# A decoder layer on eight cores: layer norms that apply mean and weight beside the root, a last store in two parts, and first loads put in order

### What does this kernel compute?

```python
z = x @ w_in                                   # split into the inputs of the two mixers
y_a = b_gate * causal_depthwise_conv(c_gate * u, conv_w)
ki = layer_norm(ki, idx_k_norm_g, idx_k_norm_b)   # index keys
y_b = dsa_sparse_attention(q, k, v, qi, ki, wi)   # each query keeps 256 keys by index score
mix = sum_branch(sigmoid(gate) * (y_br @ w_branch)) @ w_o
h = layer_norm(ALPHA * x + mix, ln1_g, ln1_b)
ff = square(relu(h @ w_up)) @ w_down
out = layer_norm(ALPHA * h + ff, ln2_g, ln2_b)

def layer_norm(x, g, b):
    mu = mean(x); xc = x - mu; var = mean(xc * xc)
    return xc * rsqrt(var + 1e-5) * g + b
```

### What was edited?

In the norms one VectorE instruction computes (x - mean) * weight while GpSimd computes the root; the scaled mean is gone. The first norm then multiplies by the root on ScalarE, in place, and adds the bias on GpSimd. The second norm multiplies by the root and adds the bias in one VectorE instruction for each half of the columns, with a store for each half; ScalarE has no part in it. The loads of x and of h into the residual's buffer wait for the new VectorE instruction instead of ScalarE's. The eight constants and the four index-query weights are issued only after two of the four pieces of the first x have landed. The planner's table of parts and durations is changed to match.

```diff
 parts_of (the planner's table)
     elif kind == "wo":
-        part("dve", 2.8, [("pe", u), ("sp", ("xr", t)), ("act", ("ln", t - 2))], ...)
+        part("dve", 4.1, [("pe", u), ("sp", ("xr", t)), ("sp", ("load", "lnp1")), ("sp", ("lh", t - 3)), ("act", ("nb", t - 3)), ("act", ("ln", t - 2))] + all_on("dve", ym_all()), ...)
     elif kind == "l3":
-        part("dve", 2.45, [("act", ("l2", u[1])), ("sp", ("load", "lnp2"))])
+        part("dve", 1.3, [("pool", ("l2", u[1])), ("dve", ("down", u[1] // 4, u[1] % 4))])
...
 act_program
         elif kind == "ln":
-            nc.scalar.activation(out=k.nn[t % 3], in_=k.xr[t % 3], func=AF.Identity, bias=mv[:, 4:5], scale=mv[:, 2:3]).then_inc(*done.on(u))
+            act.wait_ge(*pool.at(("rstd1", t)))
+            act.wait_ge(*dve.at(("hg", t)))
+            nc.scalar.activation(out=k.nn[t % 3], in_=k.nn[t % 3], func=AF.Identity, scale=k.mv[t % 2][:, 2:3]).then_inc(*done.on(u))
-        elif kind == "l2":
-            nc.scalar.activation(out=k.nn[t % 3], in_=k.xr[t % 3], func=AF.Identity, bias=mv[:, 4:5], scale=mv[:, 2:3]).then_inc(*done.on(u))
...
 dve_program
-    def scaled_mean(mv, name, t):
...
         elif kind == "wo":
             residual(t, "1", 2.0 * ALPHA, u, k.xr_in[t % 3].at(("in", t)))
+            stats(k.xr[t % 3], k.st[t % 2], k.mv[t % 2], "1", t)
             v.wait_ge(*k.w_in_s["lnp1"].at("in"))
+            v.wait_ge(*k.h_out[t % 3].at(("out", t - 3)))
+            v.wait_ge(*act.at(("nb", t - 3)))
+            v.wait_ge(*done.all(ym_all()))
+            v.wait_ge(*done.now())
+            nc.vector.scalar_tensor_tensor(out=k.nn[t % 3], in0=k.xr[t % 3], scalar=k.mv[t % 2][:, 0:1], in1=k.lng, op0=ALU.subtract,
+                                           op1=ALU.mult).then_inc(*done.on(("hg", t)))
...
         elif kind == "l3":
-            nc.vector.tensor_tensor(out=ot, in0=ot, in1=k.lng, op=ALU.mult).then_inc(*done.on(("og", t)))
-            v.wait_ge(*done.now())
-            nc.vector.tensor_tensor(out=ot, in0=ot, in1=k.lnb, op=ALU.add).then_inc(*done.on(("ob", t)))
+            ot, mv = k.nn[t % 3], k.mv[t % 2]
+            v.wait_ge(*pool.at(("rstd2", t)))
+            v.wait_ge(*done.at(("og", t)))
+            for half in range(2):
+                part = ot[:, half * 512:(half + 1) * 512]
+                nc.vector.scalar_tensor_tensor(out=part, in0=part, scalar=mv[:, 2:3], in1=k.lnb[:, half * 512:(half + 1) * 512], op0=ALU.mult,
+                                               op1=ALU.add).then_inc(*done.on(("ob", t, half)))
...
 pool_program
         elif u == ("load", "w_qi"):
+            for piece in range(2):
+                p.wait_ge(*k.x_in[0][piece].at("in"))
             for j in range(4):
                 load(k.w_qi[j], k.w_qi_d[j].rearrange("p (c n) -> p c n", c=NCH), k.qi_in[j])
...
 sp_program
         if kind == "const":
+            for piece in range(2):
+                sp.wait_ge(*k.x_in[0][piece].at("in"))
             for dst, src in ((k.ident, k.ident_d), (k.ident2, k.ident2_d), ...):
                 nc.sync.dma_start(out=dst, in_=src).then_inc(*k.const_in.on("all", 16))
...
         elif kind == "l3":
             t = u[1]
-            sp.wait_ge(*dve.at(("ob", t)))
-            nc.sync.dma_start(out=k.out_d[t * 128:(t + 1) * 128, :], in_=k.nn[t % 3]).then_inc(*k.o_out[t % 3].on(("out", t), 16))
+            for half in range(2):
+                cols = slice(half * 512, half * 512 + 512)
+                sp.wait_ge(*dve.at(("ob", t, half)))
+                nc.sync.dma_start(out=k.out_d[t * 128:(t + 1) * 128, cols], in_=k.nn[t % 3][:, cols]).then_inc(*k.o_out[t % 3].on(("out", t), 16))
```

More of the change, by code:

```diff
@@ L506, in parts_of @@
     elif kind == "xr":
-        part("sp", 0.55, [("act", ("ln", u[1] - 3)), ("sp", ("load", "lnp1")), ("sp", ("gs", 7, 3))], lag=2.0, mb=0.5)
+        part("sp", 0.55, [("dve", ("wo", u[1] - 3)), ("sp", ("load", "lnp1")), ("sp", ("gs", 7, 3))], lag=2.0, mb=0.5)
     elif kind == "wo":
@@ L510, in parts_of @@
         part("pe", 16 * mm(512), [("sp", ("load", "w_o"))] + [("pool", ("pp", dc, t // 4)) for dc in range(NCH)], take=[u + (0,), u + (1,)])
-        part("dve", 2.8, [("pe", u), ("sp", ("xr", t)), ("act", ("ln", t - 2))], frees=[u + (0,), u + (1,)])
+        part("dve", 4.1, [("pe", u), ("sp", ("xr", t)), ("sp", ("load", "lnp1")), ("sp", ("lh", t - 3)), ("act", ("nb", t - 3)), ("act", ("ln", t - 2))] + all_on("dve", ym_all()), frees=[u + (0,), u + (1,)])
     elif kind == "ln":
[L513 to L516, removed]
+        part("pool", 1.15, [("dve", ("wo", u[1]))])
+        part("act", 1.16, [("pool", u), ("dve", ("wo", u[1]))])
     elif kind == "lh":
-        part("dve", 1.3, [("act", ("ln", u[1])), ("sp", ("load", "lnp1"))])
-        part("pool", 2.45, [("dve", u)])
+        part("pool", 2.45, [("act", ("ln", u[1]))])
         part("sp", 0.55, [("pool", u)], lag=2.0, mb=0.5)
@@ L541, in parts_of @@
         t = u[1]
-        part("sp", 0.55, [("act", ("l2", t - 3))] if t > 2 else [("sp", ("lh", t))] + all_on("act", [("ln", x) for x in range(NT)]), lag=2.0, mb=0.5)
+        part("sp", 0.55, [("dve", ("down", (t - 3) // 4, (t - 3) % 4))] if t > 2 else [("sp", ("lh", t))] + all_on("dve", [("wo", x) for x in range(NT)]), lag=2.0, mb=0.5)
     elif kind == "down":
@@ L545, in parts_of @@
         part("pe", 64 * mm(512), all_on("dve", [("up", g, f) for f in range(NF)]) + all_on("sp", [("wdn", q) for q in range(8)]), take=[u + (0,), u + (1,)])
-        part("dve", 2.8, [("pe", u), ("sp", ("hr", 4 * g + t)), ("act", ("l2", 4 * g + t - 2))], frees=[u + (0,), u + (1,)])
+        tt = 4 * g + t
+        part("dve", 4.1, [("pe", u), ("sp", ("hr", tt)), ("dve", ("l3", tt - 2)), ("sp", ("load", "lnp2"))] + ([("sp", ("l3", tt - 3))] if tt > 2 else [("sp", ("lh", x)) for x in range(NT - 3, NT)] + [("act", ("nb", x)) for x in range(NT - 3, NT)]), frees=[u + (0,), u + (1,)])
     elif kind == "l2":
@@ L549, in parts_of @@
         part("pool", 1.15, [("dve", ("down", t // 4, t % 4))])
-        part("dve", 0.28, [("pool", u)])
-        part("act", 1.16, [("dve", u)] + ([("sp", ("l3", t - 3))] if t > 2 else [("sp", ("lh", x)) for x in range(NT - 3, NT)] + [("act", ("nb", x)) for x in range(NT - 3, NT)]))
     elif kind == "l3":
-        part("dve", 2.45, [("act", ("l2", u[1])), ("sp", ("load", "lnp2"))])
+        part("dve", 1.3, [("pool", ("l2", u[1])), ("dve", ("down", u[1] // 4, u[1] % 4))])
         part("sp", 0.55, [("dve", u)], lag=2.0, mb=0.5)
@@ L1160, in dve_program, with stats @@
     done, pe, act, pool = k.dve_done, k.pe_done, k.act_done, k.pool_done
-    def stats(r, st, mv, name, t, before):
+    def stats(r, st, mv, name, t):
         for q in range(2):
@@ L1166, in stats @@
         v.wait_ge(*done.now())
-        v.wait_ge(*act.at(before))
+        if name == "1":
+            v.wait_ge(*act.at(("ln", t - 2)))
+        else:
+            v.wait_ge(*done.at(("ob", t - 2, 1)))
         nc.vector.bn_aggr(out=mv[:, 0:2], in_=st[:, 0:12]).then_inc(*done.on(("var" + name, t)))
-    def scaled_mean(mv, name, t):
-        v.wait_ge(*pool.at(("rstd" + name, t)))
-        nc.vector.scalar_tensor_tensor(out=mv[:, 4:5], in0=mv[:, 0:1], scalar=-1.0, in1=mv[:, 2:3], op0=ALU.mult,
-                                       op1=ALU.mult).then_inc(*done.on(("nmr" + name, t)))
     def residual(t, name, alpha, banks, loaded):
@@ L1406, in dve_program @@
             residual(t, "1", 2.0 * ALPHA, u, k.xr_in[t % 3].at(("in", t)))
[L1407 to L1412, removed]
-            v.wait_ge(*k.w_in_s["lnp1"].at("in"))
-            nc.vector.tensor_tensor(out=k.nn[t % 3], in0=k.nn[t % 3], in1=k.lng, op=ALU.mult).then_inc(*done.on(u))
+            stats(k.xr[t % 3], k.st[t % 2], k.mv[t % 2], "1", t)
+            v.wait_ge(*k.w_in_s["lnp1"].at("in"))
+            v.wait_ge(*k.h_out[t % 3].at(("out", t - 3)))
[4 more added lines that the diff above has]
+                                           op1=ALU.mult).then_inc(*done.on(("hg", t)))
         elif kind == "hT":
@@ L1432, in dve_program @@
             residual(tt, "2", ALPHA, u, k.hr_in[tt % 3].at(("in", tt)))
-            stats(k.xr[tt % 3], k.st[tt % 2], k.mv[tt % 2], "2", tt, ("l2", tt - 2))
-        elif kind == "l2":
-            scaled_mean(k.mv[u[1] % 2], "2", u[1])
+            stats(k.xr[tt % 3], k.st[tt % 2], k.mv[tt % 2], "2", tt)
+            v.wait_ge(*k.w_in_s["lnp2"].at("in"))
+            if tt > 2:
+                v.wait_ge(*k.o_out[tt % 3].at(("out", tt - 3)))
+            else:
+                for x in range(NT - 3, NT):
+                    v.wait_ge(*k.h_out[x % 3].at(("out", x)))
+                    v.wait_ge(*act.at(("nb", x)))
+            v.wait_ge(*done.now())
+            nc.vector.scalar_tensor_tensor(out=k.nn[tt % 3], in0=k.xr[tt % 3], scalar=k.mv[tt % 2][:, 0:1], in1=k.lng, op0=ALU.subtract,
+                                           op1=ALU.mult).then_inc(*done.on(("og", tt)))
         elif kind == "l3":
             t = u[1]
```

(16 more changed lines are left out.)

### Where does the old version spend its time?

How to read it: one execution, slowest core, us unless ns; L and a number is a source line. 1 busy time by engine, 2 the same in 40 slices (tenths; PEclk the granted TensorE clock), 3 DMA queues, 4 the chain that set the end, 5 groups by cost and what they waited for, 6 DMA issues and landing times.

```text
span 1152.5 us, 20660 instructions; the slowest of 8 cores (1140.3 to 1152.5 us)
## 1 busy us (share of the span) xinstructions
PE 1047.7 (91%) x6655; PEld 466.8 (41%) x6773; DVE 661.9 (57%) x1211; ACT 536.0 (47%) x731; POOL 327.5 (28%) x798
## 2 busy tenths in 40 slices
PE   4998779588899789999988999999999999999996
PEld 2444333233434334433333444444444444444442
DVE  1267867578687898877959878523322332233233
ACT  1387868488598965767502336410330033013200
POOL 6056656465143540000336655100000000000000
PEclk9998889798999899999998999999999999999998
DMA  9722789979379824212486778822441244125011
GB/s 136 116 38 41 109 128 154 159 131 163 111 147 165 201 75 156 47 38 108 131 270 236 248 257 273 305 92 92 147 146 73 74 153 165 48 74 183 1 47 45
DMA packets 33497, 152.19 MB, mean 132 GB/s; under 512 B 5104, under 2 KB 5360, under 8 KB 27120
## 3 DMA queue, kind: packets, MB, share of 16 engines
q1 hardware_dynamic: 26496, 115.58, 29.3%
q0 software_dynamic: 6896, 35.28, 21.5%
HBM read 152.57 MB, written 54.53 MB: 180 GB/s over the span
## 4 chain that ended last, share of the span: by engine, by line
PE 77%; DMA 6%; DVE 5%; issue 5%; ACT 4%; POOL 2%; SPq 0%; DVEq 0%; ACTq 0%; POOLq 0%
PE psum L844 39%; PE psum L1012 19%; PE psum L950 5%; PE psum L986 4%; DMA g_scr<-sgs 3%; PE psum L934 3%; PE psum L897 3%; ACT ptile L1087 2%; PE psum L914 2%; DMA sgr<-g_scr 1%; DVE ptile L1329 1%; DMA xT<-x_t 1%; ACT rtmp L1055 1%; DVE sgr L1401 1%; DMA w_gs<-w_g 1%
## 5 line engine op out<-in xcount | busy, mean ns | idle before, releaser
L844 PE MATMUL psum<-mT,wup 128*128 128x512 bf16 x1002 | 222.0, 379 | 2.4 <-ACT mT L1132 1.2
L1012 PE MATMUL psum<-w_dn,upT 128*128 128x512 bf16 x1004 | 220.6, 379 | 1.1
L1087 ACT ACTIVATE ptile<-psum 128x1024 bf16<-128x1024 f32 (+3 forms) x160 | 135.7, 891 | 43.0 <-PE psum L934 42.7
L1012 PEld LDWEIGHTS psum<-w_dn,upT 128*128 128x128 bf16 x1024 | 100.2, 98 | 120.8
L1141 ACT ACTIVATE rt<-psum 128x512 bf16<-128x512 f32 x128 | 75.9, 596 | 156.3 <-PE psum L844 153.8
L844 PEld LDWEIGHTS psum<-mT,wup 128*128 128x128 bf16 x1024 | 99.7, 98 | 119.9 <-issue 1.7
L1456 POOL TENSOR_SCALAR mv<-mv 128x1 f32<-128x1 f32 (+1 forms) x36 | 12.6, 351 | 441.9 <-DVE mv L1168 418.5
L1428 DVE TENSOR_TENSOR upT<-rt 128x512 bf16<-128x512 bf16 x128 | 57.0, 449 | 129.7 <-ACT rt L1141 129.5
L844 PE MATMUL psum<-xT,w_gs 128*128 128x512 bf16 x485 | 120.7, 389 | 9.1 <-DMA w_gs<-w_g 3.2
L1307 DVE TENSOR_SCALAR_CACHE_REDUCE junk<-score,tk 128x512 bf16<-128x512 f32 (+6 forms) x70 | 107.7, 1538 | 35.5 <-POOL tk L1503 17.8
L1181 DVE SCALAR_TENSOR_TENSOR xr<-xr,psum 128x512 f32<-128x512 f32 x64 | 42.4, 682 | 119.1 <-PE psum L1012 115.3
(11 more groups left out here) (114 smaller groups left out, 1325.4 us busy)
## 6 DMA issues: line engine op xcount, KB each, us to landing
wup<-w_up_b SPq DMA_DIRECT2D x32, 1024.0 KB, 4.9
g_scr<-sgs SPq DMA_DIRECT2D x32, 512.0 KB, 9.7
sgr<-g_scr SPq DMA_DIRECT2D x32, 512.0 KB, 5.5
w_up_b<-w_up POOLq DMA_DIRECT2D x16, 512.0 KB, 10.9
w_dn_b<-w_down POOLq DMA_DIRECT2D x16, 512.0 KB, 9.1
w_dn<-w_dn_b SPq DMA_DIRECT2D x8, 1024.0 KB, 10.2
xr<-x SPq DMA_DIRECT2D x16, 512.0 KB, 5.6
h_scr<-nn SPq DMA_DIRECT2D x16, 512.0 KB, 5.6
```

Source lines behind the costliest of these rows:

```text
L844: i = nc.tensor.matmul(p, w(c), x[:, c, :], start=(c == 0), stop=(c == n - 1))
L1012: i = nc.tensor.matmul(b.f32, k.upT[f][:, t * 128:(t + 1) * 128], k.w_dn[f // 4][:, f % 4, half * 512:(half + 1) * 512], start=(f == 0), s ...
L1087: nc.scalar.activation(out=k.ptile[:, a % RING, :, 0:n], in_=ps.both(u + (0,), n), func=AF.Exp, scale=0.125).then_inc(*done.on(("exp", m, ...
```

### What were the times without the change?

| what | before |
|---|---|
| time, median of 3 runs | 1153.99 us (1153.54 to 1154.81) |
| the profiled execution's own time | 1153.53 us |
| its span, slowest core (core 4) | 1152.5 us; all cores 1140.3 to 1152.5 us |
| TensorE matmul busy (PE) | 1047.7 us, 91% |
| VectorE busy (DVE) | 661.9 us, 57% |
| ScalarE busy (ACT) | 536.0 us, 47% |
| GpSimd busy (POOL) | 327.5 us, 28% |
| chain that ended last | PE 77%, DMA 6%, DVE 5%, issue 5%, ACT 4%, POOL 2% |
| mean granted TensorE clock, slowest and fastest clock of a core | 0.970, 0.980 |

### Did it help?

Change in run time: +0.96%.

| what | before | after |
|---|---|---|
| time, median | 1153.82 us | 1164.96 us (1164.17 to 1165.39) |
| ratio to before, 95% interval | | 1.0096 (1.0080 to 1.0112) |
| the profiled execution's span, slowest core | 1152.5 us | 1163.1 us |
| first index matmuls, mean of 8 cores | 26.8 us | 37.0 us (+10.2) |
| first attention scores, mean of 8 cores | 85.6 us | 97.8 us (+12.2) |

What follows compares the result with a forecast made beforehand. The prediction took TensorE to bound most of the work outside the three changed places. Its terms, +7 us at the start, -2.9 at the end and -1 in the middle, gave about +3 us, 1157 us, range 1148 to 1163 us.

Steps and rivals of the forecast that it cites:

- the direction: Whole kernel: slower by about 3 us, with chances slower 0.54, same 0.19, faster 0.27.
- The start: First loads to first index matmuls: late constants delay the index-key statistics 6 to 8 us and TensorE waits; +7 us.
- the sum: Whole kernel: +7 us at the start, -2.9 at the end, -1 in the middle; about +3 us, 1157 us.
- That the large loads make the constants slow: Start: constants issued at 9 to 10 us take 13 to 16 us behind the large loads, landing at 23 to 26 us.
- x sooner: Start: the first x may land 1 to 2 us sooner, but the statistics then wait for the constants.
- The end: After the last matmul: statistics to last arithmetic about 2.8 us instead of 5.4, last store perhaps 0.3 us less; -2.9 us.
- The middle: Norms between merge and feed-forward: some 1.4 us shorter a tile, helping only where TensorE waits for a tile; -1 us.
- The rival: Start: constants land quickly with fewer large loads queued, start gains 1.5 us with x; 1148.5 us; chance of faster 0.27.

### Why the direction was right and the size was not

**The main cause.** The kernel became 11.1 us slower because of the two holds at the start: the eight constants on the sync engine's queue, and the four index-query weights on GpSimd's, are issued only after half of the first x has landed. With both holds taken away it took 1150.5 us, 0.9972 of the time before, so the holds cost 14 us and the new norms and half stores bring back 3. With only the constants held it took 1168.1 us (ratio 1.0133), with only the index-query weights held 1156.3 us (1.0027). The constants are the larger cause, and the two do not add up: with both, the hold of the weights also keeps the large loads behind them back, and the constants take 17.3 us on average instead of 20.5.

**The start: mechanism right, its term of +7 us too small.** This is the step that failed. The prediction said that the constants, issued with half of x in at 9 to 10 us, would take 13 to 16 us behind the large loads, that VectorE's list would hold the statistics of the index keys (the norm of the keys that index scores are computed from) behind them, 6 to 8 us late, and that this costs 7 us. The statistics came 12.1 us late on the slowest core (29.70 us against 17.61) and 10.2 us on average, and the first index matmuls as much. Three sizes were off. Half of x was in at 11.5 us on that core (9.5 to 11.6 over the cores); the pieces land close together, as all four were in at 14.18 us. The set then took 17.7 us. And TensorE, idle for 9.9 us as it waited for the index keys, was granted half its clock until after 42 us: 31 matmuls of the q projections took 8.67 us, before 7.08. That third cost stood at nothing in the sum; over the q projections the delay grows from 12.2 to 14.1 us on the slowest core, and from 10.2 to 12.2 us on average. That the direction came out rests on the mechanism that was named, and not on luck.

**That the large loads make the constants slow** was argued from one kernel's times before and is now shown: with the large loads held until the constants were in, the set took 6.7 us instead of 17.7. The Trainium skill, "DMA: Bandwidth & Descriptors", section "Issuing engines are not separate DMA queues", says that loads from all issuing engines run on the same 16 DMA engines and interleave; these two numbers agree.

**What the prediction did not see: the weights' hold stops GpSimd.** It gave the hold of the index-query weights no term. With that hold alone they came 0.6 us late on the slowest core, and this is not the cost, as TensorE, done with them, still waited 3.6 us for the index keys. GpSimd waits 7.7 us in its own list, issues the other loads 7.7 us later, and the index keys' root behind them starts at 24.8 us on average instead of 21.3. Alone this hold costs 5.8 us: 3.9 us at the first index matmuls, and most of the rest over the q projections, where the slowest core's granted clock fell to 0.50. With the constants held too the stop of GpSimd is hidden, since GpSimd's list is done at 23.6 us on the slowest core and the statistics begin only at 29.7.

**x sooner: right, and worth nothing here.** The prediction had x 1 to 2 us earlier. It lands at 13.7 us on average against 15.6 us, but the statistics then wait for the constants.

**The end: 2.9 us forecast, 1.6 measured** (2.2 with both holds away). The prediction took the root as hidden at the length it had alone, and the store as 0.3 us shorter. From the statistics to the last arithmetic it is 3.4 us instead of the forecast 2.8 (before 5.4): the power of the root beside VectorE's two-operand pass takes 1.32 us instead of 0.57, and VectorE waits 0.61 us for it. With the power held until that pass had ended it took 0.57 us again. The Trainium skill, "SBUF — State Buffer", section "Who interferes with whom", says that a VectorE instruction with two SBUF inputs contends with a GpSimd instruction that reads SBUF; both durations agree. Whether another kind of VectorE pass would slow the power as much no run shows. The store in halves was 0.2 us shorter where the constants were issued at once (2.6 us on the mean of the cores, before 2.8), about as forecast. In all three kernels that held the constants it took longer, 3.1 to 3.2 us on average. Why a hold at the start goes with a slower store at the end no run shows.

**The middle: 1 us forecast, 0.3 at most found.** With both holds away the first down-projection matmul came at 749.3 us on average, before at 749.6 us. The shorter norm of a tile is not what the stage between merge and feed-forward waits for.

**The rival** in which the constants land quickly because little is queued did not come about, because the same change let the large loads go at the same moment. Where they were kept back, the constants did land quickly, in 6.7 us, but the kernel still took 1161.7 us: GpSimd was held for 12.7 us, and the first index matmuls came at 35.6 us on average.

### What carries over to other kernels?

A load that is held back must be priced at its landing among everything that is released with it, not at the time it took in its old place: the eight small constants took 15 us there and 17.7 us when released together with the large loads. Before a wait is put ahead of a load, look at what stands behind that load in the issuing engine's own list; on an engine that also computes, the wait holds the arithmetic too. An engine that waits loses twice where its clock falls: TensorE's first matmuls after the wait ran at half the clock. Small constants that a whole in-order list waits for go out first; issued at the start, they left the kernel 14 us faster here than with both holds.

### What did the runs show of the hardware that was not expected?

- A power of one column on GpSimd took 0.57 us by itself and 1.32 us beside a VectorE pass over two operands in SBUF.
- After about 10 us without matmuls the granted clock of TensorE was 0.50 for the next matmuls, 0.78 in the stretch from 42 to 44 us, and 1.00 from 44 us on. With only the weights held, after 3.6 us without matmuls, it was 0.50 between 32 and 34 us on the slowest core.
- The last of eight small loads, 6 KB, took 3.1 us to land with no large loads queued, 11.7 us as issued before the change, 13.4 us after it, and 16.5 us when all large loads were queued by 16.1 us (each on the slowest core of its run).
- The last store, in two halves, ended 2.5 to 2.6 us after the last arithmetic on every core of the three kernels that issued the constants at once, and 2.8 to 3.6 us after it in the three that held them. The cause is open.
